# One-hot rows of expert routing: the gate moved to GpSimd, the other rows shared by VectorE and ScalarE

## The diff under test

GpSimd's one-hot row now takes two operations and two per-partition scalars: it compares with the index and multiplies by the gate. hotI no longer carries the gate. Of the four tokens of a group, VectorE makes the rows of the first two, from bf16 straight into f32, and ScalarE those of the last two, as relu(1 - |index - iota|), by two activations with a bf16 tile between them and a semaphore wait on its own first step. TensorE waits for three makers instead of two.

```diff
-        def raw(n, t):
-            return hotI[:, n % NH, t, NK // 2:NK].bitcast(BF16)
+        BY_ACT = 2
+        dist = sb("dist", [P, 2, BY_ACT, NK], BF16)
...
                         pe.wait_ge(hotJ_ready, n + 1)
                         pe.wait_ge(hotI_ready, n + 1)
+                        pe.wait_ge(hotI_dve, n + 1)
...
-            def scaled(n):
-                act.wait_ge(hotI_raw, n + 1)
-                at = 4 * (n % QUADS)
-                for t in range(4):
-                    hot = hotI[:, n % NH, t, :]
-                    ins = act.activation(hot, raw(n, t), ACT.Copy, scale=pickT[:, n // QUADS % NPT, 2, at + t:at + t + 1])
+            def one_hot(n):
+                if n % QUADS == 0:
+                    act.wait_ge(pickT_done, n // QUADS + 1)
+                if n >= NH:
+                    act.wait_ge(w_ps, n - NH + 1)
+                at = 4 * (n % QUADS) + 4 - BY_ACT
+                for t in range(BY_ACT):
+                    ins = act.activation(dist[:, n % 2, t, :], iota, ACT.Abs, scale=-1.0,
+                                         bias=pickT[:, n // QUADS % NPT, 0, at + t:at + t + 1])
+                ins.then_inc(dist_ready, 1)
+                act.wait_ge(dist_ready, n + 1)
+                for t in range(BY_ACT):
+                    ins = act.activation(hotI[:, n % NH, 4 - BY_ACT + t, :], dist[:, n % 2, t, :], ACT.Relu, scale=-1.0, bias=1.0)
                 ins.then_inc(hotI_ready, 1)
...
                 for t in range(4):
-                    ins = pool.tensor_scalar(hotJ[:, n % NH, t, :], iota, pickT[:, n // QUADS % NPT, 1, at + t:at + t + 1], None,
-                                             ALU.is_equal)
+                    tok = pickT[:, n // QUADS % NPT, :, at + t:at + t + 1]
+                    ins = pool.tensor_scalar(hotJ[:, n % NH, t, :], iota, tok[:, 1, :], tok[:, 2, :], ALU.is_equal, ALU.mult)
                 ins.then_inc(hotJ_ready, 1)
...
-                        for t in range(4):
-                            ins = dve.tensor_scalar(raw(n, t), iota_b[:, :], pickT[:, tb, 0, at + t:at + t + 1], None,
-                                                    ALU.is_equal)
-                        ins.then_inc(hotI_raw, 1)
+                        for t in range(4 - BY_ACT):
+                            ins = dve.tensor_scalar(hotI[:, n % NH, t, :], iota_b[:, :], pickT[:, tb, 0, at + t:at + t + 1],
+                                                    None, ALU.is_equal)
+                        ins.then_inc(hotI_dve, 1)
```

More of the change, by code:

```diff
@@ L1294, in routing_phase @@
             sem("r_tv"), sem("r_gexp"), sem("r_pick"), sem("r_pTp"), sem("r_pT"))
-        hotI_raw, hotI_ready, hotJ_ready = sem("r_hr"), sem("r_hi"), sem("r_hj")
+        hotI_dve, hotI_ready, hotJ_ready, dist_ready = sem("r_hr"), sem("r_hi"), sem("r_hj"), sem("r_dist")
         w_ps, w_done = sem("r_wp"), sem("r_wd")
@@ L1456, in body @@
                             if nxt < dealt(b):
-                                scaled(nxt)
+                                one_hot(nxt)
                         half = n // (QUADS // 2) % 2
```

## The program it belongs to

```
s = einsum("phcd,cnd->phcn", q, sub_keys)
sv, si = top_k(s, 16)                                   # per head and half
cand = sv[..., 0, :, None] + sv[..., 1, None, :]
cidx = si[..., 0, :, None] * 128 + si[..., 1, None, :]
tv, ti = top_k(cand, 16)
eidx = take_along_axis(cidx, ti); g = softmax(tv)
act  = gelu(einsum("phkd,pd->phk", expert_u[eidx], xt))
out  = einsum("phk,phkd->pd", g * act, expert_v[eidx])
```

## Where the time went without the edit

| | before |
|---|---|
| time, median of 3 runs | 3419.92 us |
| the profiled execution's own time | 3411.1 us |
| its span | 3409.3 us |
| GpSimd's first one-hot row starts | 953.4 us |
| GpSimd's last one-hot row starts | 1427.9 us |
| busy over the whole span: PE, DVE, ACT, POOL | 90%, 86%, 31%, 56% |

### One profiled run, no edit

The page is one execution under the profiler, slowest core; times in us unless marked ns, Lnnn a source line. Parts: engine busy times, 40 slices in busy tenths (PEclk is TensorE's granted clock), DMA queues, the critical chain, the costliest instruction groups (busy, mean ns, idle before and its releaser), DMA issues.

```text
span 3409.3 us, 48921 instructions
## 1 busy us (share of the span) xinstructions
PE 3076.2 (90%) x17637; PEld 2698.0 (79%) x17637; DVE 2918.9 (86%) x6485; ACT 1048.6 (31%) x2143; POOL 1906.9 (56%) x1740
## 2 busy tenths in 40 slices
PE   7999999978779989569999999999999999999995
PEld 4488888746779989458888888888888888888884
DVE  5555567648399999989999999999999999999997
ACT  2122222231067777622222122222222122222222
POOL 0000000000079999777776777777677767777775
PEclk8999999989899999779999999999999999999997
DMA  6322231173323454499999999999999999999995
GB/s 214 127 50 50 51 91 51 48 261 131 132 63 70 93 112 90 100 379 390 389 385 372 375 386 393 388 373 375 385 380 390 381 373 373 390 396 390 370 367 193
DMA packets 430334, 880.17 MB, mean 258 GB/s; under 512 B 196183, under 2 KB 218071, under 8 KB 428683
## 3 DMA queue, kind: packets, MB, share of 16 engines
q0 software_dynamic: 151968, 551.26, 42.2%
q1 hardware_dynamic: 276794, 324.20, 29.3%
q10 hardware_dynamic: 1328, 1.57, 0.1%
HBM read 809.65 MB, written 67.27 MB: 257 GB/s over the span
## 4 chain that ended last, share of the span: by engine, by line
DVE 22%; PE 12%; issue 10%; DMA 6%; POOL 6%; ACT 1%; DVEq 0%; POOLq 0%; ACTq 0%; SPq 0%
DVE arena L1950 10%; POOL arena L1768 6%; PE a L1815 5%; PE v L1837 4%; DVE arena L1941 4%; DMA arena<-in_expert_u,experts 3%; DVE vlo L1964 3%; PE vr L1837 3%; DVE ulo L1956 1%; DVE arena L1987 1%; DMA arena<-in_expert_v,experts 1%; DMA arena<-in_expert_v 1%; DVE w L1971 1%; DVE wlo L1976 1%; DMA h2T<-h_d 1%
## 5 line engine op out<-in xcount | busy, mean ns | idle before, releaser
L1768 POOL DMA_INDIRECT arena<-in_expert_u,experts x512 | 702.0, 1371 | 246.8 <-issue 128.4
L1768 POOL DMA_INDIRECT arena<-in_expert_v,experts x512 | 684.2, 1336 | 265.4 <-DVE arena L1950 138.6
L1950 DVE SCALAR_TENSOR_TENSOR arena<-arena,wgt 128x1024 f32<-128x1024 f32 x508 | 651.0, 1282 | 27.7 <-DMA arena<-in_expert_v,experts 3.8
L1941 DVE CUSTOM_DVE_ANT_1 arena<-arena,h2T 128x1024 f32<-128x1024 f32 x512 | 608.9, 1217 | 29.8 <-DMA arena<-in_expert_u,experts 20.7
L1480 POOL TENSOR_SCALAR hotJ<-cst,pickT 128x128 f32<-128x128 f32 x640 | 442.5, 708 | 129.1 <-ACT pickT L1453 96.5
L1815 PE MATMUL a<-h2T_hi,uhi 128*128 128x320 f32 x2048 | 346.7, 312 | 47.2 <-DVE ulo L1956 47.2
L1837 PE MATMUL v<-vhi,whi 128*128 128x512 f32 x768 | 306.6, 399 | 84.5 <-DVE vlo L1964 70.6
L1815 PEld LDWEIGHTS a<-h2T_hi,uhi 128*128 128x128 f32 x2048 | 316.4, 190 | 54.1 <-DVE ulo L1956 49.2
L1815 PE MATMUL a<-h2T_lo,uhi 128*128 128x320 f32 x2048 | 344.7, 311 | 0.0
L1815 PE MATMUL a<-h2T_hi,ulo 128*128 128x320 f32 x2048 | 342.6, 309 | 0.0
L1815 PEld LDWEIGHTS a<-h2T_lo,uhi 128*128 128x128 f32 x2048 | 313.8, 189 | 0.0
(11 more groups left out here) (321 smaller groups left out, 5999.2 us busy)
## 6 DMA issues: line engine op xcount, KB each, us to landing
arena<-in_expert_v SPq DMA_DIRECT2D x128, 512.0 KB, 8.3
ub<-in_expert_uT SPq DMA_DIRECT2D x126, 512.0 KB, 7.2
weight_d<-arena SPq DMA_DIRECT2D x10, 4096.0 KB, 21.0
arena<-weight_d SPq DMA_DIRECT2D x128, 320.0 KB, 6.4
wa<-in_w_ada SPq DMA_DIRECT2D x8, 2048.0 KB
W<-in_w_heads SPq DMA_DIRECT2D x8, 2048.0 KB, 13.6
wa_o<-in_w_ada SPq DMA_DIRECT2D x4, 2048.0 KB
wq<-in_w_pq SPq DMA_DIRECT2D x4, 2048.0 KB, 16.6
```

What stands on the lines that cost most here:

```text
L1768: pool.indirect_dma_start(ring[:, r, :], None, table, bass.IndirectOffsetOnAxis(experts[:, gb, k % SLOTS:k % SLOTS + 1], 0)).then_inc(land ...
L1941: dve.tensor_tensor_reduce(u, u, h2, 1.0, 0.0, ALU.mult, ALU.add, dots[:, k:k + 1]).then_inc(used, 1)
L1950: dve.scalar_tensor_tensor(dst, src, wk, dst, ALU.mult, ALU.add).then_inc(used, 1)
```

## On the chip

Slower: a run takes 2.7% more time than it did.

| | before | after |
|---|---|---|
| time, median of 4 runs each | 3419.57 us | 3509.22 us |
| ratio, 95% interval | | 1.0268, 1.0245 to 1.0292 |
| the profiled execution's own time | 3411.1 us | 3513.34 us |
| its span | 3409.3 us | 3511.5 us |
| first to last one-hot row of GpSimd | 475.1 us | 569.8 us |

The kernel is slower by 2.7%, about 90 us. The busy time by stretch, from GpSimd's first one-hot row to its last, shows where (length; PE, PEld, DVE, ACT, POOL with their counts; clock; DMA share and GB/s). It answers to the earlier trace rows.

The account below looks back on a forecast made before the run. VectorE bound the 475.1 us one-hot stretch; after the change GpSimd would. Its 442 us plus about 13 us of waits make 455 us, 20 us less, so 3400 us if the multiplication is free; range 3388 to 3465.

Parts of the forecast that it names:

- VectorE binds the stretch before, with GpSimd close behind: Routing phase, while one-hot rows are dealt: of 475.1 us VectorE is busy 453.4 us, GpSimd 11 us behind.
- VectorE's and ScalarE's new work does not bind: One-hot rows: VectorE falls to about 395 us, saving 55 to 60; ScalarE comes to about 390 us, with 32 us allowed.
- GpSimd then sets the pace: One-hot stretch: GpSimd's 442 us of rows is a floor that VectorE's savings do not lower.
- The multiplication rides in the same pass for nothing: GpSimd's one-hot rows: multiplying by the gate adds no time, so the kernel loses 20 us, to 3400 us.
- Some 35 ns a row is enough to eat the gain; 100 ns give 3464 us: GpSimd's rows: second operation and scalar cost time, 6.4 us per 10 ns a row; chance of slower 0.40.
- About 455 us if the multiplication were free: One-hot stretch: GpSimd's 442 us plus about 13 us of remaining waits.
- GpSimd is held up by VectorE's long two-input operations, and the change does not touch that: GpSimd's rows: about 617 ns undisturbed, 708 ns on average, four in 8.82 us beside those operations, which VectorE's savings leave.
- The tail stays: After the last group of one-hot rows: the tail stays; no size given.

## Afterwards

### Why the prediction was wrong

- **VectorE binds the stretch before, with GpSimd close behind.** Right as a reading of busy time: 453.4 and 442.4 of 475.1 us. What mattered was how close. With the gate multiplication left out of the changed kernel, and so VectorE relieved at an unchanged price on GpSimd, the kernel took 3406.31 us against 3409.81 us, ratio 0.9982 (0.9966 to 0.9998). VectorE's load had some 6 us to give, because GpSimd stood right behind it: it was still busy for 448.4 of 468.3 us.
- **VectorE's and ScalarE's new work does not bind.** Right, though both sizes missed: VectorE was to fall to about 395 us of busy time in the stretch and was busy for 429.06 us, ScalarE was to come to about 390 us and was busy for 350.08 us. VectorE's rows fell from 132.4 to 86.8 us, a saving of 45.6 us where 55 to 60 were forecast (a row's mean is 333 ns in f32 against 282 ns in bf16), and the stretch holds more of VectorE's other work (16 instead of 14 of its longest operations, over 2048 columns). ScalarE's two steps took 106.0 + 81.4 = 187.4 us, less than the 199.8 us of the scaling that they replaced, where the forecast allowed 32 us more than that. VectorE was idle for 83.5 us and ScalarE for 206.0 us waiting for TensorE.
- **GpSimd then sets the pace.** Right, and more completely than forecast: it was busy for 569.80 of 569.80 us. TensorE waited 109.7 us for its rows.
- **The multiplication rides in the same pass for nothing.** This is the step that failed, and it decides the outcome. The forecast gave a loss a chance of 0.40, but put the extra price at nothing in its main sum. The main cause of the 90 us is the price of a GpSimd row with two operations and two per-partition scalars: 794 ns at the median against 600 ns with one comparison. Times 640 rows that is 124 us; 32.6 us of it replaced waits that GpSimd had before, and the stretch grew from 475.1 to 569.8 us. Two runs show it from both sides. With the gate multiplication alone put on GpSimd in the kernel before, the time was 3509.58 us, as slow as the full change with 3509.22 us. With the multiplication alone taken out of the changed kernel, the row was back at 597 ns, the stretch at 468.3 us and the kernel at 3406.31 us: the loss was gone. A run with other forms of the row splits the 194 ns: 121 to 125 ns came with the second operation, 72 to 76 ns with the second per-partition scalar.
- **Some 35 ns a row is enough to eat the gain; 100 ns give 3464 us.** The rule (6.4 us for every 10 ns a row) was right, the size was not: 100 ns set the range's upper end at 3465 us, and the row cost 194 ns more. By the same rule 194 ns make 442 + 124 = 566 us of GpSimd work, which the trace shows within 4 us. No row of the kernel before has a GpSimd operation of that form, as the prediction said, so the range had no row to lean on.
- **About 455 us if the multiplication were free.** Measured with the multiplication left out: 468.3 us. GpSimd's rows came to 448.4 us instead of 442 and its waits for TensorE to 19.7 us instead of 13, a figure that the forecast gave without a reason.
- **GpSimd is held up by VectorE's long two-input operations, and the change does not touch that.** Right: what rows took beyond the median cost 69 us before and 72 us after, and 56 of the 72 us fall on rows that ran beside such operations. At the end of the stretch ten rows took 14.85 us while VectorE ran such operations, where ten medians make 7.9 us. The Trainium skill, SBUF — State Buffer, section "Who interferes with whom", says that a VectorE instruction with two SBUF inputs contends with a GpSimd instruction that reads SBUF; the trace agrees: the longest row, 4986 ns, starts 0.1 us behind such a VectorE operation.
- **The tail stays.** Nearly: from the end of GpSimd's last row to the expert phase's first load of the routing weights it was 39.2 us before (1428.5 to 1467.7) and 41.7 us after (1525.4 to 1567.1), most of it the last store of 4 MB, which takes 35.5 us before and 38.4 us after.

### What to carry to other kernels

Before moving work to an engine, compare it with the engine that is second: here the binding engine had 11 us of busy time more than the one that was given the extra work, so only a few microseconds were to be had (some 6 were measured), and of the 124 us added all but the 32.6 us that GpSimd had waited before were paid. A second operation in an instruction that exists already is not free on GpSimd, even if the number of instructions and of elements stays; time one such instruction before building on it. The scaling by the gate was not free on ScalarE either: it took 56 us of that engine's time (199.8 us with it, 143.4 us for the same copies without). But ScalarE had 118 us to spare in the stretch, and GpSimd had 33.

### What the runs showed of the hardware

- A GpSimd comparison of a 128x128 f32 tile with a per-partition scalar takes 597 to 600 ns; with a multiplication by a constant 722 ns; with the multiplication by a second per-partition scalar 794 ns. Counted in that order, 121 to 125 ns are the second operation and 72 to 76 ns the second per-partition scalar in place of a constant.
- Halving the columns takes far less than half away: 439 ns for 64 columns with one operation, 580 ns with two. From 64 and 128 columns, an estimate is 2.5 ns a column and 281 ns fixed with one operation (158 ns over 64 columns), and 3.3 ns a column and 366 ns fixed with two operations and two scalars (214 ns over 64 columns).
- The Trainium skill, GPSIMD Engine Reference, section "3.1 Elementwise — side-by-side cycle accounting", gives one rate, 1.03 cycles an element, for k ≤ 2. If k counts the operations on an element, which that section does not say, a second operation would cost nothing. The measurement decides for this instruction: its second operation cost about 122 ns over 128 columns.
- On ScalarE a one-hot row in two activations takes 586 ns of busy time (187.4 us for 320 rows; instructions that follow each other overlap): |index - iota| with a per-partition bias takes 382 ns on average, relu(1 - x) 301 ns. A copy from bf16 to f32 takes 386 ns with a per-partition scale and 301 ns without, so that scalar costs 85 ns on ScalarE. VectorE's comparison from bf16 into f32 takes 333 ns on average against 282 ns into bf16.
